# A decoder step on one core: the stages behind the first projection run on 256 and 256 tokens in place of 512

## The edit

The prompt's first half keeps its norm and projection on 512 tokens (`FIRST_HALF`). Its later stages run for tokens 0 to 255 without experts (`FIRST_SPAN`, products split in two as before) and then for tokens 256 to 511 beside experts (`NEXT_SPAN`, plain float32, reading the projection's results from memory). The last span is as before. Two of the four gate blocks are computed in the projection, two in the gaps of the first span's HGRN and attention. The experts take 14 turns in the first span's queries, 66 beside the next span and 177 beside the last. The attention's streams of dilation 4 and 16 are then tiles of 2 x 64 and 8 x 16 rows with masks of their own. The sixth ring slot serves parts 87 to 151, and the query stage of the last span gets a higher pace.

```diff
 class GateBlocks:
-    BLOCKS = 4
+    BLOCKS = 2
...
 class Opening(Alone):
-    TURNS = 24
+    TURNS = 14
+    PER_HEAD = 2 + len(FIRST_SPAN.tiles)
...
-MORE_FROM, MORE_TO = 33, 125
+MORE_FROM, MORE_TO = 87, 151
...
-SPANS = (Span("_p", 0, 512, ((0, 512),), 512, False, True), Span("_q", 512, 544, ((0, 272), (272, 272)), 512, True, False))
+FIRST_HALF = Span("_p", 0, 512, ((0, 512),), 512, False, True)
+FIRST_SPAN = Span("_a", 0, 256, ((0, 256),), 512, False, True)
+NEXT_SPAN = Span("_b", 256, 256, ((0, 256),), 512, False, False)
+LAST_SPAN = Span("_q", 512, 544, ((0, 272), (272, 272)), 512, True, False)
...
+LAST_PACE = {query_phase: 1.6}
 MOD_US = 250.0
+NEXT_PARTS = 80
+NEXT_US = 489.0
 FRONT_PARTS = 257
-FRONT_US = 2140.87
+FRONT_US = 2281.0
...
+        T = span.prompt
+        k = T // r
+        own, before = (M_OWN, M_BEFORE) if k == P else (masks.index((k, True)), masks.index((k, False)))
+        for m in range(r * k // P):
+            out.append((g, stream(r, k, m, b), [(stream(r, k, m, b), own)] + ([(stream(r, k, m, b - 1), before)] if b else []), P // k))
...
-        first_gains = front(SPANS[0], Alone(), False, opening, None)
+        front(FIRST_HALF, FIRST_SPAN, Alone(), opening, None, None)
         later[0].hold_rows(keep)
-        beside = Beside(later[0], FRONT_PARTS, FRONT_US, Opening.TURNS)
-        front(SPANS[1], beside, True, None, first_gains)
+        beside = Beside(later[0], NEXT_PARTS, NEXT_US, Opening.TURNS)
+        first_gains = front(None, NEXT_SPAN, beside, None, None, LAST_SPAN)
+        beside = Beside(later[0], FRONT_PARTS, FRONT_US, NEXT_PARTS)
+        front(LAST_SPAN, LAST_SPAN, beside, None, first_gains, None)
         phase(experts_rest, "_rest", True, later[0], FRONT_PARTS)
```

More of the change, by code:

```diff
@@ L65, in full, with prompt @@
         return [t for t in self.tiles if t[1] == P]
+    @property
+    def prompt(self):
+        return P * len(self.full)
 class Order:
@@ L447, in __init__ @@
         self.nc, self.x = nc, x
-        self.w = keep("branch_w" + tag, [P, 2, 2, HEADS, P])
+        self.w, self.begun = keep("branch_w" + tag, [P, 2, 2, HEADS, P]), False
         self.landed = [nc.alloc_semaphore(name="branch_w0_in" + tag), nc.alloc_semaphore(name="branch_w1_in" + tag)]
@@ L455, in first @@
     def first(self):
-        self.load(0)
-        self.load(1)
+        if not self.begun:
+            self.begun = True
+            self.load(0)
+            self.load(1)
 class OutWeights:
@@ L712, in __init__ @@
         self.before = len(column_blocks(BLOCK)) - self.BLOCKS
[L714 to L718, removed]
     def sp(self, t):
         sp = self.nc.sync
-        if t in (1, 8):
-            self.load(3, t // 8)
         u = t - 2
@@ L726, in sp @@
             sp.wait_ge(self.staged, u + 1)
-            row = T_GATE + u * P
+            row = T_GATE + 2 * D - self.UNITS * P + u * P
             sp.dma_start(self.dram["h_t"][row:row + P, self.span.first:self.span.first + BLOCK], self.stage[:, u % 2, :]).then_inc(self.stored[u % 2], 16)
@@ L733, in pool @@
     def pool(self, t):
[L734 to L744, removed]
+        pass
     def pe(self, t):
@@ L804, in project_phase @@
     blocks = blocks[:all_blocks - ahead]
-    SPLIT, LOADED = len(blocks) + GateBlocks.SPLIT, len(blocks) + GateBlocks.SPLIT + 1
+    SPLIT = LOADED = len(blocks) + GateBlocks.SPLIT
     W_SLOTS = GateBlocks.SLOTS if span.split else 2
@@ L853, in _ @@
         if span.split:
-            load(len(blocks) + 2)
             for half in range(2):
@@ L967, in hgrn_phase @@
     N_P = len(span.full)
+    PER = 1
     f_raw, q_in, g_in = sb("f_raw", [P, 2, HEADS, P]), sb("q_in", [P, 2, HEADS, P]), sb("g_in", [P, 2, HEADS, P])
@@ L1070, in _ @@
             beside.sp(cost(n) * 0.2)
-            beside.gap("sp", 1)
+            beside.gap("sp", PER)
         if span.samples:
@@ L1091, in _ @@
             beside.pool(cost(n) * 0.2)
-            beside.gap("pool", 1)
+            beside.gap("pool", PER)
     @block.scalar
@@ L1159, in _ @@
             beside.act(cost(n) * 0.2)
-            beside.gap("act", 1)
+            beside.gap("act", PER)
     @block.vector
@@ L1361, in _ @@
             beside.pe(cost(n) * 0.2)
-            beside.gap("pe", 1)
+            beside.gap("pe", PER)
         if span.samples:
@@ L1404, in spread @@
     return rows[:, :, b * DEC_T:b * DEC_T + DEC_T * SPREAD].rearrange("p h (t x) -> p h t x", x=SPREAD)[:, :, :, 0]
-M_OWN, M_BEFORE, M_FOUR, M_FOUR_BEFORE = range(4)
-RES = 4
+M_OWN, M_BEFORE = range(2)
 def attention_tiles(span):
@@ L1415, in window, with stream @@
         return lambda t: [(slice(0, P), t[n * P:(n + 1) * P, :])]
[L1417 to L1425, removed]
+    def stream(r, k, m, n):
+        per = P // k
+        return lambda t: [(slice(e * k, (e + 1) * k), t[0:SEQ, :].rearrange("(i r) c -> r i c", r=r)[m * per + e][n * k:(n + 1) * k])
+                          for e in range(per)]
+    T = span.prompt
+    b = span.first // T
     out = []
@@ L1428, in attention_tiles, with span_masks @@
         m = at // P
[L1429 to L1433, removed]
-    return out
+        out.append((0, window(m), [(window(m), M_OWN)] + ([(window(m - 1), M_BEFORE)] if m else []), 1))
+    masks = span_masks(T)
+    for g in range(1, G):
+        r = GROUPS[g][1]
+        k = T // r
+        own, before = (M_OWN, M_BEFORE) if k == P else (masks.index((k, True)), masks.index((k, False)))
+        for m in range(r * k // P):
+            out.append((g, stream(r, k, m, b), [(stream(r, k, m, b), own)] + ([(stream(r, k, m, b - 1), before)] if b else []), P // k))
+    return out
+def span_masks(tokens):
+    return [(P, True), (P, False)] + [(tokens // r, own) for _, r in GROUPS[1:] if tokens // r < P for own in (True, False)]
 def attention_phase(nc, ph, span, beside, const, consts, dram, past_keys, q_s, s_rows):
@@ L1441, in attention_phase @@
     N = len(jobs)
-    E = max(len(keys) for _, _, keys in jobs)
+    PER = 1
+    E = max(len(keys) for _, _, keys, _ in jobs)
     NQ = G * WIDTH
@@ L1450, in attention_phase @@
     result = sb("att_result", [P, 2, HEADS, DH + 2])
-    masks = sb("att_masks", [P, 4, P])
+    kinds = len(span_masks(span.prompt))
+    masks = sb("att_masks", [P, kinds, P])
     turned = psum("att_turned", [P, RING_T, HEADS, P])
@@ L1470, in attention_phase @@
     block = ph.block()
-    parts_of = lambda j: 4 if jobs[j][0] == 2 else 1
+    parts_of = lambda j: jobs[j][3]
     qk_landed = lambda j: 16 * sum(parts_of(i) * (1 + len(jobs[i][2])) for i in range(j % 2, j + 1, 2))
@@ L1483, in load_keys @@
                 return
-            g, queries, keys = jobs[j]
+            g, queries, keys, _ = jobs[j]
             s = j % 2
@@ L1495, in load_values @@
                 return
-            g, _, keys = jobs[j]
+            g, _, keys, _ = jobs[j]
             s = j % 2
@@ L1513, in _ @@
         load_keys(0)
-        sp.dma_start(masks[:].rearrange("p a b -> p (a b)"), consts["att_masks"]).then_inc(masks_in, 16)
+        sp.dma_start(masks[:].rearrange("p a b -> p (a b)"), consts[f"att_masks{span.prompt}"]).then_inc(masks_in, 16)
         load_values(0)
@@ L1522, in _ @@
         for j in range(N):
-            g, queries, _ = jobs[j]
+            g, queries, _, _ = jobs[j]
             load_keys(j + 2)
@@ L1531, in _ @@
             beside.sp(12.0)
-            beside.gap("sp", j % 2)
+            beside.gap("sp", 1 if PER > 1 else j % 2)
         for s in range(2):
@@ L1557, in score @@
                 return
-            _, _, keys = jobs[j]
+            _, _, keys, _ = jobs[j]
             s, k = j % 2, len(keys)
@@ L1563, in score @@
                 turn(lambda h: k_raw[:, s, e, h * DH:(h + 1) * DH])
-            beside.half_unit()
+            for _ in range(PER):
+                beside.half_unit()
             pe.wait_ge(turned_copied, turns[0])
@@ L1709, in _ @@
             beside.act(12.0)
-            beside.gap("act", j % 2)
+            beside.gap("act", 1 if PER > 1 else j % 2)
 def shape_constants():
@@ L1728, in attention_constants @@
     t = np.arange(P)
[L1729 to L1735, removed]
+    for tokens in (BLOCK // 2, BLOCK):
+        kinds = span_masks(tokens)
+        open_ = np.zeros((len(kinds), P, P), bool)
+        for n, (k, own) in enumerate(kinds):
+            if k == P:
+                open_[n] = t[None] <= t[:, None] if own else t[None] >= t[:, None]
+            else:
+                open_[n] = (t[None] // k == t[:, None] // k) & ((t[None] <= t[:, None]) | (not own))
+        out[f"att_masks{tokens}"] = np.where(open_, 0.0, MASKED).astype(np.float32).transpose(1, 0, 2).reshape(P, -1)
     inv = (THETA ** (-np.arange(0, ROT, 2, dtype=np.float32) / np.float32(ROT))).astype(np.float32)
@@ L1846, in _ @@
             beside.pool(COST)
-            beside.gap("pool", 1)
+            beside.gap("pool", 4 // N)
         beside.gap("pool", 2)
@@ L2028, in load @@
```

(49 more changed lines are left out.)

6 lines of the change are left out of this document (2 added, 4 removed).

## The computation

```python
n1 = rms_norm(x, norm1_w) * (1 + sc1) + sh1
h = n1 @ w_in                                   # 1024 x 8704: 17 blocks of 512 columns
qa, fa, ia, ga, qb, kb, vb, gl = split(h)       # gl: the last 4 blocks, the two branch gates
oa = rms_norm(hgrn_chunked(qa, 1 - f, ia, log(f), S0)) * silu(ga)      # recurrence over tokens, 4 heads
ob = merge(dilated_window(q[g], k[g], v[g], dil, 128) for dil in (1, 4, 16))   # 3 groups, 4 heads each
x = x + g1 * ((sigmoid(gl_a) * (oa @ w_branch_a) + sigmoid(gl_b) * (ob @ w_branch_b)) @ w_out)
n2 = rms_norm(x, norm2_w) * (1 + sc2) + sh2
# experts: per token and each of 8 heads the 16 best of 16384
q = rms_norm(n2 @ wq)                           # 1024 x 2048
s1, s2 = q[..., :128] @ k1.T, q[..., 128:] @ k2.T
eidx, score = top16 of all sums of the 16 best of s1 and the 16 best of s2
y = sum over 8 heads and 16 picks of softmax(score) * gelu(n2 . u[eidx]) * v[eidx]
x = x + g2 * y
```

## The kernel as it stood

| | |
|---|---|
| time, median of 3 (lowest, highest) | 4416.77 us (4406.45, 4421.81) |
| span of the profiled execution | 4435.7 us |
| busy: TensorE, VectorE, ScalarE, GpSimd | 3251.9, 2593.4, 1955.8, 1472.8 us |
| moved by DMA | 1447.75 MB, of which 1107.36 MB by the queue of the gathers |
| first projection | 61 to 390 us |
| HGRN, attention, merge of the first half | 390 to 671 us |
| branch, output, queries of the first half | 671 to 1000 us |
| first gather of experts | 896 us |
| second front beside the experts | 1000 to 3030 us |
| of it, its projection | 1102 to 1820 us |
| experts alone | 3030 to 4435 us |

### Its profile

The page is one execution under the profiler, slowest core; times in us unless marked ns, Lnnn a source line. Parts: engine busy times, 40 slices in busy tenths (PEclk is TensorE's granted clock), DMA queues, the critical chain, the costliest instruction groups (busy, mean ns, idle before and its releaser), DMA issues. The chain is left out here.

```text
span 4435.7 us, 46775 instructions
## 1 busy us (share of the span) xinstructions
PE 3251.9 (73%) x14243; PEld 1706.6 (38%) x14243; DVE 2593.4 (58%) x6557; ACT 1955.8 (44%) x6710; POOL 1472.8 (33%) x1175
## 2 busy tenths in 40 slices
PE   6998868874999999786754687985555555555556
PEld 4677754642543346444432454651111111111111
DVE  2362334476557745584646536656766766766774
ACT  2122431145457734483532225544545545545554
POOL 4543102352322233231212112223444444444443
PEclk8998889986999999787976898987867677777769
DMA  6533244389999999796999978889999999999998
GB/s 258 198 138 129 71 154 171 115 347 356 393 384 356 378 365 387 288 358 232 402 315 383 369 277 308 348 321 383 421 404 421 420 404 415 413 403 414 415 407 334
DMA packets 313374, 1447.75 MB, mean 326 GB/s; under 512 B 42913, under 2 KB 104257, under 8 KB 164770
## 3 DMA queue, kind: packets, MB, share of 16 engines
q0 software_dynamic: 152064, 1107.36, 62.4%
q1 hardware_dynamic: 146690, 330.19, 21.0%
q10 hardware_dynamic: 14368, 7.21, 0.6%
HBM read 1377.25 MB, written 74.57 MB: 327 GB/s over the span
## 5 line engine op out<-in xcount | busy, mean ns | idle before, releaser
L2928 POOL DMA_INDIRECT uv_ring<-in_peer_uv,pick_idx x1024 | 1134.5, 1108 | 2255.1 <-PE expert_acc L3089 1929.2
L3089 PE MATMUL expert_acc<-uv_ring,diag 128*64 128x512 f32 x3968 | 1263.8, 773 | 665.6 <-ACT diag L3059 629.4
L3016 DVE SCALAR_TENSOR_TENSOR uv_ring<-uv_ring,n_pairs 128x1024 f32<-128x1024 f32 x1024 | 1246.5, 1230 | 672.9 <-DMA uv_ring<-in_peer_uv,pick_idx 639.9
L3089 PEld LDWEIGHTS expert_acc<-uv_ring,diag 128*64 128x64 f32 x3968 | 293.8, 163 | 1519.5 <-ACT diag L3059 994.2
L3046 ACT ACTIVATE gelu_cube<-dots_now 128x2 f32<-128x2 f32 x528 | 105.6, 200 | 929.7 <-DVE uv_ring L3016 854.3
L3054 ACT ACTIVATE pick_weight<-gelu_tanh,pick_share 128x1 f32<-128x1 f32 x1056 | 350.8, 379 | 17.6
L3059 ACT ACTIVATE diag<-half_pattern,pick_weight 128x64 f32<-128x64 f32 x1024 | 300.4, 340 | 16.6
L956 PE MATMUL h_acc_q<-in_w_all_q,n_all_q 128*128 128x512 f32 x640 | 286.8, 601 | 0.0
L3049 ACT ACTIVATE gelu_tanh<-gelu_cube,dots_now 128x1 f32<-128x1 f32 x1056 | 253.3, 286 | 16.2
L3051 ACT ACTIVATE pick_share<-dots_now,pick_prob 128x1 f32<-128x1 f32 x1056 | 245.4, 280 | 0.0
L953 PE MATMUL h_acc_q<-n_all_q,in_w_all_q 128*128 128x272 f32 x896 | 218.0, 399 | 10.0 <-DMA in_w_all_q<-in_w_in 10.0
(11 more groups left out here) (457 smaller groups left out, 4784.8 us busy)
## 6 DMA issues: line engine op xcount, KB each, us to landing
in_w_p<-in_w_in SPq DMA_DIRECT2D x34, 1024.0 KB, 7.2
in_w_all_q<-in_w_in SPq DMA_DIRECT2D x17, 2048.0 KB
ada_w<-in_w_ada SPq DMA_DIRECT2D x10, 2048.0 KB, 8.8
uv_ring<-in_peer_uv,pick_idx POOLq DMA_INDIRECT x1024
past_keys_q<-in_past_keys SPq DMA_DIRECT2D x16, 1024.0 KB
past_rows_q<-in_past_values SPq DMA_DIRECT2D x16, 1024.0 KB
score_pair<-scores SPq DMA_DIRECT2D x66, 128.0 KB
wq_raw_p<-in_peer_wq SPq DMA_DIRECT2D x16, 512.0 KB, 5.7
```

What stands on the lines that cost most here:

```text
L2928: pool.indirect_dma_start(self.rows_of(part, s), None, self.x["peer_uv"][0], bass.IndirectOffsetOnAxis(ap=self.idx[:, q % 2, s, k:k + 1], ...
L3016: ins = dve.scalar_tensor_tensor(out=row, in0=row, scalar=1.0, in1=self.n2[:, tile % 2, s if tile < LAST_TILE else 0, :], op0=ALU.mult, op ...
L3089: ins = pe.matmul(self.acc[s * 64:(s + 1) * 64, c, :], self.diag[:, part % DIAGS, s, :], rows, start=first, stop=last)
```

## A guess before measuring

Only the last front's end, 3030 us before, was taken to move the kernel's end. The terms 800 + 500 + 1830 gave 3130 us, 100 us later; half was taken off, giving 4465 us, range 4360 to 4560.

## Measured

New time over old: 1.064, so slower.

The changed kernel takes 4699.55 us (median; 4695.57 to 4707.68), the kernel before 4411.61 us in the same comparison: a ratio of 1.064 (95% interval 1.061 to 1.067), 288 us slower. The profiled executions differ by 258 us; the one of before lies high among its times.

What follows compares the result with a forecast made beforehand.

Steps and rivals of the forecast that it cites:

- The 271 parts behind the fronts stay as they are.: Experts alone, after the last front: 271 parts unchanged, 1405 us at a full DMA share, 5.2 us a part.
- First pass 200 us shorter.: First span, now half the tokens after the projection: it ends near 800 us instead of 1000.
- Next span 500 us.: Added span with 66 parts: 343 us for gathers alone plus about 170 us for its own transfers, 500 us.
- Last span 200 us shorter.: Last span, 177 parts instead of 233: 37 us saved in the projection, 150 to 190 us in other stages.
- The way to the other side, 4370 us,: Gathers fill idle DMA time before 896 us, 56 parts come back at 5.2 us: 4370 us; faster by over 0.3%: 0.33.
- Half of the sum taken off.: Last front's end, summed as 100 us later: half removed because order and idle DMA time were only estimated, giving 4465 us.
- Moving two gate blocks: First half's projection: two gate blocks add 50 us; the stages up to the first gather, with half the gate units, take 300 us.

## Looking back

### Why the prediction was wrong

The main cause of the loss is the second pass through all the stages behind the projection. With no expert beside it, that pass for 256 tokens (256 to 511, here the next span) takes 362 us, while halving the tokens shortened the first pass by only 193 us (it ended at 850 instead of 1043 us). What else the change moved did not pay for the rest: the 66 expert parts beside the new pass cost 243 us there (605 - 362), and the 56 parts taken off the last span gave back 156 us. In all 605 - 193 - 156 = 256 us, against 258 us between the profiles; the timed executions differ by 288 us, as the profiled one of before was longer than its timed ones. With no expert beside the second pass, and 243 parts beside the last span, the kernel still took 4656 us, 5% over the kernel before.

Point by point:

- **"The 271 parts behind the fronts stay as they are."** Right: 1426 us against 1424. No time could come from there. Parts 0 to 255 belong to the first 512 tokens, and a later one waits for scores of the last span's queries, so the fronts held 257 parts before and after, and an earlier start only shares the same parts out anew.
- **First pass 200 us shorter.** Right: 193 us. The two ends, 1000 us before and 800 after, were some 40 to 50 us early, since the end of the queries had been taken at their last product (984 us), while their last scores were stored from 1031 us on and the next stage began at 1043; that fell out of the difference. The projection grew by 37 us, where 50 had been estimated.
- **Next span 500 us. This is the step that failed**, a term of the sum that was too small: it took 605 us. The price had been put together from DMA time, 66 x 5.2 us for gathers and 170 us for its own transfers. DMA time was in fact near that estimate, 481 us (0.38 x 362 + 66 x 5.2) or 508 by the DMA share of 0.84 in the changed kernel, but it does not set the length. The stages' own chain is 362 us, and each part adds 3.7 us to it: 2.9 in HGRN and 2.8 in attention, 4.7 in the queries, where TensorE waited 39 us for the queries' own weights instead of 13 without gathers. Stages do not halve with the tokens: HGRN, attention, merge, branch, output and queries took 626 us for 512 tokens at once (24 parts in the queries) and 416 + 361 us in two halves (14 parts). Attention alone went from 99 to 81 + 94 us, with 19 tiles of keys instead of 15, with tiles of 8 pieces instead of 4, and at a lower granted clock (0.71 and 0.74 instead of 0.83). With each tile moved as one transfer of 128 neighbouring rows (so that the attention works on other rows) the kernel took 4672 us instead of 4700.
- **Last span 200 us shorter.** Too much: 156 us for 56 parts, 2.8 each. In the projection 24 parts, not 19, were worth 69 us, 2.9 each and not the 1.9 of their matmuls; elsewhere 32 parts brought 87 us, 2.7 each, where up to 5.2 had been put down because the DMA share was high (0.94 in attention). In attention that was near the truth, 36 us for 8 parts fewer; in the merge, at a share of 0.95, about 5 fewer brought 9 us. With no expert beside it the span took 1282 us, so all 177 parts cost it 3.0 us each: beside a front some 40% of a part is hidden, and a part taken away gives back only the rest. With 243 parts it took 2012 us, the same 3.0 us a part, and its DMA share was 0.90: on the whole no sign of full DMA engines.
- **The way to the other side, 4370 us,** had gathers fill idle DMA time early and all 56 parts come back at 5.2 us. They came back at 2.8. The 4370 us was also not added up: with 56 x 5.2 = 291 us off the last span the prediction's own terms give 800 + 500 + 2030 - 291 = 3039 us for the last front, 9 us later than before, and not 47 us earlier.
- **Half of the sum taken off.** The terms gave 100 us slower, and 50 us were dropped as a hedge. The two terms that were off, 105 us in the next span and 44 us in the last, both lengthened the kernel instead, with 7 us from the first pass: 100 + 105 + 44 + 7 = 256 us. The direction held, the size and the range did not.
- **Moving two gate blocks** was put at the projection's growth, to be made up in the shorter HGRN and attention. Alone, with the first half undivided, it made the kernel 0.5% slower (ratio 1.005, 1.003 to 1.008; 4450.6 against 4424.7 us): about a tenth of the loss.

What stays open: two halves took 777 us where the undivided stages took 626, and how much of the extra in merge, branch and output (62 of the 151 us) is the start of each stage, how much the narrower matmuls and how much the second half's plain float32 products is not shown; nothing was run on that. Nor was the part of the lower granted clock in attention's 76 us separated. The 3.7 us of a part in the next span against 3.0 in the last lies mainly in the queries (4.7 each there), in part in the wait for their weights; the rest is not explained.

### What to carry to other kernels

Price a stage that is run twice on half the work by what it takes alone, stage by stage with its starts, weights and pieces of tiles, and not by its DMA time or by half its length. Price background work by what it costs beside its host (3.0 us a part here) and not by what it costs alone (5.3 us): only work that leaves the stretch where nothing hides it (here the experts behind the fronts) is worth the full price, and before making room earlier ask whether any work can leave that stretch. A high DMA share in a stage does not say that a gather less shortens it by a gather's time; two runs, with and without the background work, give both prices at once.

### What the runs showed of the hardware

Issuing plain transfers was a limit where there were many. Without experts beside it, the sync engine issued the attention's transfers of 16 rows (32 KB) at 0.46 us each, with nothing between them for 40 us. Two transfers of 128 rows (256 KB each) in the same stage took 0.90 us to issue, so their number counted and not their size.

The Trainium skill, page "DMA: Bandwidth & Descriptors", section "Issuing engines are not separate DMA queues", says that issuing from several engines saves only the sequencer's time to start a transfer, "which is usually small relative to the DMA itself". For these transfers it was not small: by an estimate from the 407 GB/s of the gathers alone, 32 KB are 80 ns of data, and issuing took 0.46 us. From issue to landing the same loads took 1.8 us, but those times overlap and the issues do not.

Gathers delayed the landing of other transfers. The loads of keys in the second pass's attention, 44 of them, landed 18.5 us (median) after their issue in the changed kernel and 1.8 us without experts:

```profile
DMA to landing us min/median/max: 3.6/18.5/23.4
DMA to landing us min/median/max: 1.8/1.8/7.5
```

The attention's stores landed after 12.0 us instead of 1.7, and the queries' weights after 11.0 instead of 4.5. Issuing a store took the same 0.42 us (median) in both kernels.

Prices were additive over a wide range: from the kernel without experts beside the second pass and the last span, and from the changed kernel, the one with 243 parts beside the last span was forecast at 4650 us and took 4656.
